# Two units of u with one transfer, in the tiles behind the queries

**Profile.** How to read it: one execution, slowest core, us unless ns; L and a number is a source line. 1 busy time by engine, 2 the same in 40 slices (tenths; PEclk the granted TensorE clock), 3 DMA queues, 4 the chain that set the end, 5 groups by cost and what they waited for, 6 DMA issues and landing times. The chain is left out here.

```text
span 4953.9 us, 82212 instructions
## 1 busy us (share of the span) xinstructions
PE 4596.5 (93%) x29542; PEld 4327.9 (87%) x29542; DVE 2456.2 (50%) x4257; ACT 1545.6 (31%) x2329; POOL 2479.6 (50%) x1763
## 2 busy tenths in 40 slices
PE   6999959997799798999999999998999999999889
PEld 5888848884389797999999999998899999999789
DVE  4477755551152202779576344443565565656421
ACT  3222214441143223223455233332333333333222
POOL 5678822230034342445443677775556565665333
PEclk9999979998799899999999999999999999999989
DMA  3222213337834421224444989998777777777332
GB/s 107 74 96 94 95 45 110 103 105 278 314 107 134 165 87 58 94 91 138 152 182 171 329 314 321 327 332 292 260 286 266 271 283 266 275 276 274 115 98 96
DMA packets 354715, 926.53 MB, mean 187 GB/s; under 512 B 41810, under 2 KB 123218, under 8 KB 303602
## 3 DMA queue, kind: packets, MB, share of 16 engines
q1 hardware_dynamic: 279090, 570.86, 33.8%
q0 software_dynamic: 37872, 272.25, 14.2%
q10 hardware_dynamic: 37584, 81.15, 4.4%
HBM read 838.12 MB, written 86.02 MB: 187 GB/s over the span
## 5 line engine op out<-in xcount | busy, mean ns | idle before, releaser
L2504 PE MATMUL val_y_ps<-val_wt,val_v 128*128 128x416 f32 x6144 | 1183.5, 353 | 30.1 <-POOL val_v L2489 30.1
L2504 PEld LDWEIGHTS val_y_ps<-val_wt,val_v 128*128 128x128 f32 x6144 | 1141.6, 188 | 72.0 <-issue 30.4
L243 PE MATMUL rt_acc<-xn_act,rt_w_hi 128*128 128x416 f32 x4096 | 1125.6, 356 | 19.1 <-POOL rt_w_rest L233 18.7
L233 POOL TENSOR_TENSOR rt_w_rest<-rt_w_raw,rt_w_hi 128x512 fp32r<-128x512 f32 x576 | 743.4, 1308 | 664.1 <-ACT rt_w_hi L228 658.7
L2489 POOL TENSOR_TENSOR val_v<-val_v_raw,val_v 128x2048 fp32r<-128x2048 f32 x128 | 592.3, 4627 | 464.8 <-ACT val_v L2535 464.7
L243 PEld LDWEIGHTS rt_acc<-xn_act,rt_w_hi 128*128 128x128 f32 x4096 | 760.2, 189 | 38.2 <-POOL rt_w_rest L233 30.3
L243 PE MATMUL rt_acc<-xn_act,rt_w_rest 128*128 128x416 f32 x2048 | 716.1, 350 | 0.0
L2585 DVE TENSOR_TENSOR out_xT<-out_xT,val_y_ps 128x416 f32<-128x416 f32 x512 | 299.8, 585 | 488.4 <-PE val_y_ps L2504 464.4
L228 ACT ACTIVATE rt_w_hi<-rt_w_raw 128x512 fp32r<-128x512 f32 x576 | 347.7, 630 | 516.6 <-DMA rt_w_raw<-in_peer_uT 303.8
L2411 DVE CUSTOM_DVE_ANT_0 rt_space<-rt_space,rt_mid 128x2048 f32<-128x2048 f32 x128 | 292.9, 2288 | 433.4 <-DMA rt_space<-in_peer_u,out_row_id 433.4
L2535 ACT ACTIVATE val_v<-val_v_raw 128x2048 fp32r<-128x2048 f32 x128 | 245.7, 1920 | 625.5 <-PE val_y_ps L2504 624.8
(11 more groups left out here) (389 smaller groups left out, 7230.9 us busy)
## 6 DMA issues: line engine op xcount, KB each, us to landing
rt_w_raw<-in_peer_uT SPq DMA_DIRECT2D x512, 256.0 KB
val_v_raw<-in_peer_vp SPq DMA_DIRECT2D x128, 1024.0 KB, 4.9
scan_w_raw<-in_w_in SPq DMA_DIRECT2D x128, 256.0 KB, 3.0
pages_K<-in_cache_kT SPq DMA_DIRECT2D x64, 512.0 KB
pages_V<-in_cache_v SPq DMA_DIRECT2D x64, 512.0 KB, 12.1
hid_scratch<-rt_hid ACTq DMA_DIRECT2D x128, 208.0 KB
gate_scratch<-rt_space ACTq DMA_DIRECT2D x13, 2048.0 KB, 7.2
val_hid<-hid_scratch SPq DMA_DIRECT2D x32, 832.0 KB
```

What stands on the lines that cost most here:

```text
L233: e.tensor_tensor(self.rest[:, s, 0:nk, :], self.raw[:, s, 0:nk, :], self.hi[:, s, 0:nk, :].bitcast(F32), ALU.subtract).then_inc(self.rest ...
L243: mm = e.matmul(acc[:, h, 0:width], w[:, s, k, :], act[:, kt0 + k, a, col + h * width:col + (h + 1) * width], start=first and k == 0 and w ...
L2504: mm = e.matmul(y_ps[:, t % 2, 0:DW], v[:, c % 2, a, j, t * P:(t + 1) * P], wt[:, g % 2, j, b, :], start=j == 0 and a == 0 and b == 0, sto ...
```

**Old kernel.**

| | us |
|---|---|
| median of three runs | 4964.93 |
| lowest and highest | 4948.6 and 4974.22 |
| the profiled execution | 4955.71 |
| its span | 4953.9 |
| TensorE matmul, busy | 4596.5 (93%) |
| GpSimd, busy | 2479.6 (50%) |
| VectorE, busy | 2456.2 (50%) |
| ScalarE, busy | 1545.6 (31%) |

**Computes.**

```python
def one_block(args):
    x_blk, i_blk, g_blk = args
    act = jax.nn.gelu(jnp.einsum('nd,nhkd->nhk', x_blk, expert_u[i_blk]))
    return jnp.einsum('nhk,nhkd->nd', g_blk * act, expert_v[i_blk])
```

**Change tried.** The loads of all tiles behind the queries (B, C and D) take two units at a time: one transfer of 512 KB, rows of 4 KB, into two neighbouring slots, which raises the semaphore of the even slot by 16. It waits until both slots have been split. ScalarE then waits for that one semaphore for both units of a pair. The tiles interleaved with the queries are loaded as before, and the buffers keep their size: four slots, now two pairs.

```diff
-    def split_hi(self, e, i, per, u, nk=UNIT):
+    def load_two(self, e, i, per, u, src):
+
+        e.wait_ge(self.rest_done, i * per + (u + 2))
         s = u % RING
-        e.wait_ge(self.landed[s], i * (16 * (per // RING)) + 16 * (u // RING + 1))
+        e.dma_start(self.raw[:, s:s + 2].rearrange("p s k c -> p (s k) c"), src).then_inc(self.landed[s], 16)
+
+    def split_hi(self, e, i, per, u, nk=UNIT, two=False):
+        s = u % RING
+        e.wait_ge(self.landed[s - s % 2 if two else s], i * (16 * (per // RING)) + 16 * (u // RING + 1))
         e.wait_ge(self.used, i * per + (u + 1))
...
             with e.Fori(0, (PK - T_A) // 2) as i:
-                for u in range(2 * U):
-                    w.load(e, i, 2 * U, base(T_A) + u, columns(k.peer_uT, i * 2 + (T_A + u // U), UNIT * (u % U)))
+                for u in range(0, 2 * U, 2):
+                    w.load_two(e, i, 2 * U, base(T_A) + u,
+                               columns(k.peer_uT, i * 2 + (T_A + u // U), UNIT * (u % U), 2 * UNIT))
```

More of the change, by code:

```diff
@@ L2157, in _ @@
                 for u in range(U):
-                    w.split_hi(e, 0, 0, base(t) + u)
+                    w.split_hi(e, 0, 0, base(t) + u, two=True)
                     if u == 1:
@@ L2166, in _ @@
             for u in range(2):
-                w.split_hi(e, 0, 0, base(FIRST_C) + u)
+                w.split_hi(e, 0, 0, base(FIRST_C) + u, two=True)
             def chunk(i, c):
@@ L2173, in chunk @@
                     for u in range(2):
-                        w.split_hi(e, i, 4 * U, base(FIRST_C) + c * 2 * U + 2 * b + 2 + u)
+                        w.split_hi(e, i, 4 * U, base(FIRST_C) + c * 2 * U + 2 * b + 2 + u, two=True)
                     for g in range(2):
@@ L2193, in _ @@
                 for u in range(2 * U):
-                    w.split_hi(e, i, 2 * U, base(FIRST_D) + u + 2)
+                    w.split_hi(e, i, 2 * U, base(FIRST_D) + u + 2, two=True)
                     if u % U == U - 1:
@@ L2198, in _ @@
             for u in range(2):
-                w.split_hi(e, 0, 0, base(PK - 1) + u + 2)
+                w.split_hi(e, 0, 0, base(PK - 1) + u + 2, two=True)
             single(PK - 1)
```

**After the run.** Change in run time: +1.5%.

| | before | after |
|---|---|---|
| median, us | 4964.7 (4 runs, 4948.6 to 4974.22) | 5036.11 (4 runs, 5028.3 to 5044.2) |
| ratio to before | | 1.0152, 95% interval 1.0132 to 1.0172 |
| span of the profiled execution, us | 4953.9 | 5026.5 |
| TensorE matmul, busy us | 4596.5 | 4613.6 |

What follows compares the result with a forecast made beforehand. TensorE was taken to set the time where the change acts. Half of its 15.6 us of waits returned, some 7 us off the end, and nothing elsewhere gave 4958 us as likeliest, range 4925 to 5005 us.

Steps and rivals of the forecast that it cites:

- Two pairs per 9.05 us of TensorE work leave about 6 us for a pair to land: Gather stretch: a pair, asked for after two 1.30 us splits, has about 6 us to land; a single unit had over 7.
- The strongest way to the other side: Gather stretch: pairs land in about 7 us, cycle 9.6 to 10 us, costing 40 to 60 us; slower by over 0.5%: 0.23.
- without often stopping TensorE: Gather stretch: the stream of u comes late, yet TensorE waited only 15.6 us in 13 waits, ScalarE 303.8 us in 169.
- over 7: Gather stretch, before the change: a single unit had over 7 us to land, against about 6 us for a pair.
- up to twice its share: Gather stretch: if engines alternate between queues packet by packet, 4 KB rows give the stream up to twice its share.
- outweigh this by a little: Gather stretch: the larger share slightly outweighs the pair's later ask and common landing, some 7 us off the end.
- Nothing in the other stages: Tiles behind the queries ahead of the gather stretch: transfer engines under half busy, so no change in time expected.
- Half of the 15.6 us back: Gather stretch: half of TensorE's 15.6 us of waiting for landings is regained, some 7 us off the end.
- about 20 us: Gather stretch: the most a better stream can return, TensorE's 15.6 us of waits plus a few us of lowered clock.

**Why the prediction was wrong.**

**The main cause of the measured outcome.** A slot of the landing ring is asked for, its unit lands, ScalarE copies and GpSimd subtracts (the split), and the slot is asked for again. In the ring of only four slots, this round beside the gather of expert rows grew from 9.32 to 10.29 us per tile of four units, while TensorE needs 9.06 us. Merging two loads lengthened it twice, by the late ask for the even slot and by the common landing. Over 77 tiles 0.97 us are 75 us, where 71 us were measured. It is shown by giving the pairs a landing ring of eight slots there and changing nothing else of them: the kernel then took 4932.13 us beside 4951.95 us of the kernel before. It is not the 4 KB rows: the same pairs with rows of 2 KB were slower still, 5060.42 us.

**Where the 0.97 us come from.** The even slot is empty 1.75 us longer before it is asked for (1.92 instead of 0.17), as the pair waits for the odd unit's split. And by the odd slot, which is asked for at once, the landing came 0.23 us later (6.77 instead of 6.54 us from ask to split), while the odd unit spends 3.34 us from the start of its split to its end instead of 2.63, because both units of a pair begin at once and GpSimd does them one after the other, at times with the issue of a gather (0.95 us) between. Each half of this was run alone on single transfers of 2 KB rows: asking for both units only when both slots are split took 5004.31 us, splitting only when both have landed took 5031.49 us, both beside 4951.95. So neither long rows nor a large transfer are needed for the loss.

**"Two pairs per 9.05 us of TensorE work leave about 6 us for a pair to land": this step failed.** It took off only two subtractions of 1.30 us, 2.60 us in all. Measured, 3.88 us pass in the mean from the start of a pair's first copy to the end of its second subtraction: ScalarE's copy comes ahead of them, and at times the issue of a gather (0.95 us) between them. At TensorE's pace this leaves 9.06 - 0.17 - 3.88 = 5.01 us for the landing, and from the ask to the first copy 6.22 us passed. The strongest way to the other side named just this, a round of 9.6 to 10 us and 5015 us; the round was 10.29 us, with 6.22 us in the mean to the first copy instead of its 7 for the landing, and more work behind it. The mechanism stood in the text, weighed too low, and its size was too small.

**The stream is late "without often stopping TensorE", which waited 15.6 us: this was read as slack.** The forecast priced from it what a better stream could return; what a longer round would cost was priced only in the way to the other side. But ScalarE waited 303.8 us for landing units in a stretch of 740 us, and the round of the kernel before was already 9.32 us against 9.06. The prediction gave a single unit "over 7" us to land; with the copy and the wait for GpSimd it had 9.06 - 0.16 - 2.63 = 6.27 us from ask to split and took 6.54. The ring had no reserve, so each further 0.1 us in the round costs some 77 x 0.1 = 8 us at the end, an estimate that the 0.97 us and the 71 us bear out.

**Rows of 4 KB give the stream "up to twice its share", which was to "outweigh this by a little": the direction was right, not the balance.** Pairs with long rows beat pairs with short rows by 0.0064 of the time, about 32 us, and were split 0.35 us sooner after the ask; a part of this, at most some 15 us, is that TensorE's clock was at its lower level for 27.3 us instead of 56.9. It gives back less than a third of what pairs with short rows cost, a ratio of 1.0216. That the engines alternate packet by packet was argued and not shown; what is shown is that the time on the engines for each MB hardly fell: 31.2% of 650 us for 66.07 MB, 3.07 us, against 30.6% for 63.51 MB, 3.13 us, in pairs with 2 KB rows and 33.6% for 73.39 MB, 2.98 us, in the kernel before. The Trainium skill, DMA: Bandwidth & Descriptors, Queues, rings and completion order, says that each transfer engine takes turns between its queues by whole packets, typically of some 9 to 17 descriptors, which is not the single row that this profile counts as a packet. The sooner landing agrees with such turns and doesn't prove them.

**"Nothing in the other stages": right.** Before 2700 us the windows are alike, 1897 and 1898 multiplies from 2400 to 2700 us. There the same pairs cost nothing: the transfer engines are at most 0.51 busy instead of 0.84. In the tiles beside VectorE's tables the even slot is asked for 1.44 us after it is free, and its pair is split 5.06 us after the ask, in the mean.

**"Half of the 15.6 us back": wrong in sign.** The bound of "about 20 us" for a better stream was close. Taking the stream's lateness away altogether, with single units in eight slots beside the gather, took 4928.84 us beside 4957.41 us, a ratio of 0.994 (0.9919 to 0.9961). With pairs in eight slots 20 us came back and with single units 29 us, and from the first to the last multiply beside the gather both took 700.6 us where the kernel before took 724.0. More slots recover this time, not larger transfers.

The Trainium skill, DMA: Bandwidth & Descriptors, Rules for kernel authors, advises to coalesce many small transfers into one large, and says that under 64 KB one pays mostly overhead. The loads here had 256 KB already, and for them the measurement decides against going on: with the ring's bytes fixed, pairing took the stretch from 324 to 294 GB/s. Its section Anatomy of one DMA gives, for transfers issued by GpSimd, about 2.0 us and the bytes at 436 GB/s; an estimate by it is 2.6 us for 256 KB and 3.2 us for 512 KB. The loads here are issued by SyncE. The profile page of the kernel before shows 3.0 us for the 256 KB loads of another stage; beside the gather the runs show 5.3 us for 256 KB (single loads, both asked for once both slots are split) and 7.0 us for 512 KB (pairs in eight slots), so a time to land has to be read from the stretch in question.

**What to carry to other kernels.**

For a ring fed by transfers, add up one slot's round (ask to landing in that very stretch, the steps that free it with their queueing, back to the ask) and compare it with what the consumer needs for the whole ring; if the two are within a few per cent, there is no reserve, however little the consumer waits yet. In a ring of the same bytes, merging two transfers halves the number in flight and ties each slot to its neighbour twice, at the ask and at the landing. When the users of a stream wait long for landings while the transfer engines aren't full, give the ring more slots, in memory that another stage has left, before changing the transfers.

**What the runs showed of the hardware that was not expected.**

Rows of 4 KB used hardly less time on the transfer engines per byte than rows of 2 KB: 3.07 against 3.13 us per MB for pairs in four slots, 2.95 against 2.99 with eight slots (34.3% of 650 us for 75.47 MB, 34.5% for 75.11 MB). But beside a gather with rows of 8 KB a pair of long rows was split 0.35 us sooner after its ask, some of which goes with TensorE's clock. And the transfer engines could carry 334 GB/s in this stretch at a busy share of 0.94, where the kernel before reached 324 and 0.92: the gather and the stream together were not limited by what the engines can carry, but by how early the stream was asked for.
